# ConvFFN of a Trainium2 layer kernel: value and gate of a chunk in one PSUM bank, up-projection two chunks ahead

## The chip, the cores and the metric

One Trainium2 chip, all 8 cores, one launch. Each core computes 2048 tokens of the layer; nothing passes between cores. The metric is the device time in microseconds of the slowest core. Engines are named as in the profile: PE (TensorE, matmuls; PEld its weight loads), ACT (ScalarE), DVE (VectorE), POOL (GpSimd), SP (the queue that issues most DMAs).

## What is computed

A layer over x of 2 by 8192 tokens with 1024 features. A mixer (a gMLP branch and a bidirectional mLSTM branch) gives x1 after a LayerNorm; then comes the channel mixer, which is what this change is about:

```
h   = x1 * (1 + sc2) + sh2                    # per feature
a   = h @ w_up                                # 1024 -> 5376
a   = dwconv3(a) along rows of 64 tokens      # 3 taps and a bias per feature, no crossing of rows
val, gate = a[:2688], a[2688:]
f   = (silu(gate) * val) @ w_down             # 2688 -> 1024
out = LayerNorm(ALPHA * x1 + g2 * f)
```

## The kernel before

The program is written as a list of operations, each with its engine, the tiles it reads and the tiles it writes (`Prog.op`, L65). Operations of an engine run in the order in which they are written. From the tiles follow the waits: a reader waits for the last writer, a writer for the last writer and all readers since. PE does not wait for PE. There is one semaphore for each engine; of several operations of one engine that have to be waited for, the last one counts (L75 to L89).

The stages ahead of the FFN are, in order: weights and modulation, states of other segments (L410 to L479), projections of the core's own tokens (L521 to L657), the scan (L696 to L760), head norm, output projection and first LayerNorm (L838 to L892). PSUM is 8 banks of 512 fp32 columns, tiles PT[0] to PT[7] (L213 to L215); the scan names pairs of them PPT (L690, L691).

The FFN (L903 to L1015) takes the 16 token tiles of 128 in 8 pairs, `ip` = 0 to 7, of 256 tokens. w_up and w_down are in SBUF as bf16, partly loaded only while the FFN begins (L905, L907). For a pair:

- `ffn_loads` (L924) loads x1, two DMAs on SP; for the next pair it is called after chunk 2.
- `ffn_transposes` (L929): 16 transposes on PE (L936) into banks 2 to 5, 16 ACT operations (L940) that scale, shift and write h2T.
- `ffn_fcloop` (L944): 21 chunks `fc`. A chunk is 128 value features and the 128 gate features that belong to them.
  - `up(fc)`: 8 matmuls of 256 columns for the value into one bank, 8 for the gate into another (L954); banks 2 and 3 for even chunks, 4 and 5 for odd ones.
  - `ew(fc)`: for value and gate in turn, on ACT the centre tap with the bias, tcv = P * w1 + b (L966), and on DVE the left tap (L968) and the right tap (L970), both read from PSUM and added to tcv; then on ACT the silu of the gate (L973) and on DVE the product into gTf (L974), bf16.
  - `wd(fc)`: 4 matmuls of 512 columns (L982) that add to the accumulators in banks 0, 1, 6 and 7.
- `ffn_epilogue` (L996): DVE multiplies the accumulators by g2 (L1002) and adds ALPHA * x1 (L1004), then the LayerNorm (L813: statistics on DVE, Ln and Exp on ACT at L511 and L512, scaling at L819, two POOL operations) and the store.

After the chunks of a pair come the next pair's transposes and then the epilogue (L1011 to L1015). The order of the work in the chunk loop is written out by hand:

```
        up(0)
        for fc in range(NFC):
            if fc + 1 < NFC:
                up(fc + 1)
            ew(fc)
            wd(fc)
```

So PE's order is up(0), up(1), wd(0), up(2), wd(1), and so on. ACT's order in chunk fc is value pass, gate pass (L966 twice), silu; DVE's is L968, L970 for the value, L968, L970 for the gate, L974. There are 2 gTf buffers, 4 tcv buffers (2 for each parity of the chunk) and 2 sgl buffers.

Of the kernel before, what the change touches and what calls it, by code (L numbers as in the profile page):

```python
# [7 lines left out]
AF = mybir.ActivationFunctionType  # L8
ALU = mybir.AluOpType
# [16 lines left out]


class T:
    __slots__ = ("name", "w", "rs", "dsem", "dcnt")

    def __init__(self, name):
        self.name = name
        self.w = None
        self.rs = []
        self.dsem = None
        self.dcnt = 0
# [15 lines left out]
class Prog:  # L52
# [12 lines left out]
    def op(self, eng, fn, reads=(), writes=(), dma=None):  # L65
        o = Op(eng, fn, dma is not None)
        deps = []
        for t in reads:
            if t.w is not None:
                deps.append(t.w)  # L70
        for t in writes:
            if t.w is not None:
                deps.append(t.w)
            deps.extend(t.rs)
        best = {}  # L75
        for d in deps:
            if d.is_dma:
                key = ("dma", d.sem.num)
                if key not in best or d.val > best[key].val:
                    best[key] = d  # L80
            else:
                if eng == "pe" and d.eng == "pe":
                    continue
                key = ("eng", d.eng)
                if key not in best or d.idx > best[key].idx:
                    best[key] = d
        for d in best.values():
            o.deps.append(d)
# [81 lines left out]
def build_nc():  # L170
# [41 lines left out]

    PBALL = nc.alloc_psum_tensor("pball", [128, 4096], F32)  # L213
    PB = [PBALL[:, i * 512:(i + 1) * 512] for i in range(8)]
    PT = [T("pb%d" % i) for i in range(8)]  # L215

    cst = sb("cst", [128, 4, 128]); t_cst = T("cst")
    ident = cst[:, 0, :]; triU = cst[:, 1, :]; triL = cst[:, 2, :]; ones = cst[:, 3, :]
# [469 lines left out]
    dn = [sb("dn%d" % i, [128, 4]) for i in range(2)]; t_dn = [T("dn%d" % i) for i in range(2)]  # L688
    r4 = [sb("r4%d" % i, [128, 4]) for i in range(2)]; t_r4 = [T("r4%d" % i) for i in range(2)]
    PP = [PBALL[:, (2 + 2 * d) * 512:(4 + 2 * d) * 512] for d in range(2)]  # L690
    PPT = [T("pp0"), T("pp1")]  # L691
    h_first = [True] * NT

    vsd = [sb("vsd%d" % i, [128, 4, 129], BF16) for i in range(2)]; t_vsd = [T("vsd%d" % i) for i in range(2)]
# [215 lines left out]
    bcast_row(40, g2bc, t_g2bc, t_xt[0], xt[0][:])  # L910
    h2T_q = [ARENA[:, A_SP + 6144:A_SP + 6144 + 2048].rearrange("p (a b) -> p a b", a=8), PAb[:, 6144:8192].rearrange("p (a b) -> p a b", a=8)]
    t_h2T_q = [T("h2T0"), T("h2T1")]
    gTf = [ARENA[:, A_SP + 8192 + i * 256:A_SP + 8192 + (i + 1) * 256] for i in range(2)]; t_gTf = [T("gTf%d" % i) for i in range(2)]
    tcv = [sb("tcv%d" % i, [128, 256]) for i in range(4)]; t_tcv = [T("tcv%d" % i) for i in range(4)]
    sgl = [sb("sgl%d" % i, [128, 256]) for i in range(2)]; t_sgl = [T("sgl%d" % i) for i in range(2)]
    zt2 = sb("zt2", [128, D])
# [27 lines left out]
    def ffn_fcloop(ip):  # L944
# [1 line left out]
        h2T = h2T_q[q]; t_h2T = t_h2T_q[q]  # L946

        def up(fc):
            par = fc % 2
            for which in range(2):  # L950
                ch = fc + which * NFC
                pbk = 2 + 2 * par + which
                for k in range(8):
                    p.op("pe", lambda e, k=k, ch=ch, pbk=pbk: e.matmul(PB[pbk][:, 0:256], lhsT=w_up[:, k, ch * 128:(ch + 1) * 128], rhs=h2T[:, k, :],  # L954
                                                                      start=(k == 0), stop=(k == 7)), reads=[t_wup, t_h2T], writes=[PT[pbk]])

        def ew(fc):
            par = fc % 2
            for which in range(2):
                ch = fc + which * NFC  # L960
                pbk = 2 + 2 * par + which
                tb = 2 * par + which
                Pv = PB[pbk][:, 0:256]
                P3 = Pv.rearrange("p (r w) -> p r w", w=64)
                t3 = tcv[tb][:].rearrange("p (r w) -> p r w", w=64)
                p.op("act", lambda e, ch=ch, Pv=Pv, tb=tb: e.activation(out=tcv[tb][:], in_=Pv, func=AF.Identity, bias=fcb[:, ch:ch + 1], scale=fcw[:, ch, 1:2]),  # L966
                     reads=[PT[pbk], t_fcw, t_fcb], writes=[t_tcv[tb]])
# [6 lines left out]
            p.op("dve", lambda e: e.tensor_tensor(out=gTf[par], in0=tcv[tv][:], in1=sgl[par][:], op=ALU.mult),  # L974
                 reads=[t_tcv[tv], t_sgl[par]], writes=[t_gTf[par]])

        def wd(fc):
            par = fc % 2
            for tt in range(2):
                for hlf in range(2):  # L980
                    bk = ACC[tt][hlf]
# [140 lines left out]
```

How the kernel before makes its waits and increments, by code:

```python
        def run(e, eng):  # L121
            waited = {}
            for o in me.q[e]:
                for d in o.deps:
                    k = d.sem.num
                    if waited.get(k, 0) >= d.val:
                        continue
                    eng.wait_ge(d.sem, d.val)
                    waited[k] = d.val
                ins = o.fn(eng)
                if o.need_inc:
                    ins.then_inc(o.sem, 16 if o.is_dma else 1)
            if e == "sp":
                for t in me.dma_tiles.values():
                    eng.wait_ge(t.dsem, t.dcnt)
```

## Time and profile before

| | |
|---|---|
| median of 3 runs | 3078.11 us (3074.33 to 3084.19) |
| the profiled execution's own time | 3082.16 us |
| its span, slowest core (core 4) | 3080.6 us; all cores 3068.4 to 3080.6 us |
| mean granted TensorE clock | 0.724 to 0.727 of full on every core |
| busy over the span | PE 1648.6 us (54%), DVE 1252.6 (41%), ACT 1038.2 (34%), POOL 299.8 (10%) |

The table's last line is for the whole program; the parts of it have different limits, so a change in the FFN is read from the FFN's own stretch, which is the last 756 us. "PEclk" in the rows is the granted share of TensorE's clock: 1.00 is 2.4 GHz, 0.50 is 1.2 GHz. In a timeline row the first number is the start in us, the second the time from the first start to the last end of the merged instructions, then engine, line, operation, what it writes and reads, and the count; in brackets stand the engine's idle time before it and what ended that. Starts of instructions of one engine that follow each other can lie some 0.1 us ahead of the end of the one before, since the ends contain the pipeline.

### The profile page before, as it was taken

How to read it: one execution, taken by the hardware profiler on the slowest of the kernel's cores; microseconds unless marked ns; L12 is line 12 of the kernel's file. 1: busy time of each engine (PE TensorE's matmuls, PEld its weight loads, DVE VectorE, ACT ScalarE, POOL GpSimd, SP SyncE). 2: the span in 40 equal slices, each digit the busy share in tenths (PEclk: the TensorE clock that was granted, in tenths of full speed). 3: DMA queues.
4: the chain of work that ended last, by engine and by line, in shares of the span. 5: the costliest groups of instructions: out<-in, count | busy, mean ns of one | idle time of the engine just before them, and what ended most of it. 6: DMA issues, size and time to landing. Idle time of an engine off the chain costs nothing.

```text
span 3080.6 us, 35641 instructions; the slowest of 8 cores (3068.4 to 3080.6 us)
## 1 busy us (share of the span) xinstructions
PE 1648.6 (54%) x9830; PEld 964.2 (31%) x9830; DVE 1252.6 (41%) x3274; ACT 1038.2 (34%) x2314; POOL 299.8 (10%) x266
## 2 busy tenths in 40 slices
PE   4045966947934444545455332213321787777775
PEld 0022423514412233323333221101111555454443
DVE  0122132141132323232333456437750666666666
ACT  0124524505522323333333463001001444444443
POOL 0200020020020000000000000022220011111111
PEclk9566977968956666666666555656655998898888
DMA  8301201202101121212111200632226000000000
GB/s 197 47 25 42 71 10 53 68 1 62 49 21 51 42 66 41 63 42 65 45 59 42 38 1 1 136 89 82 82 72 139 6 28 28 28 28 28 28 15 15
DMA packets 99821, 154.29 MB, mean 50 GB/s; under 512 B 28189, under 2 KB 61085, under 8 KB 98602
## 3 DMA queue, kind: packets, MB, share of 16 engines
q1 hardware_dynamic: 87802, 126.86, 13.0%
q0 software_dynamic: 11824, 25.15, 5.2%
q8 instruction: 83, 1.36, 0.2%
q14 instruction: 112, 0.92, 0.1%
HBM read 147.78 MB, written 29.36 MB: 58 GB/s over the span
## 4 chain that ended last, share of the span: by engine, by line
DVE 27%; PE 27%; issue 15%; ACT 13%; DMA 13%; POOL 2%; DVEq 2%; ACTq 0%; SPq 0%; POOLq 0%
PE pball L440 9%; DVE s_tcv L968 5%; DMA s_arena<-w_down 3%; PE pball L447 3%; PE pball L635 3%; ACT s_tcv L966 3%; DVE s_tcv L970 3%; DMA s_xt<-x 3%; DMA s_arena<-w_in 3%; PE pball L533 2%; DMA s_arena<-w_up 2%; PE pball L321 2%; DVEq L128 2%; DVE s_arena L592 2%; ACT s_arena L326 1%
## 5 line engine op out<-in xcount | busy, mean ns | idle before, releaser
L326 ACT ACTIVATE s_arena<-pball,s_mod 128x128 bf16<-128x128 f32 x544 | 249.4, 460 | 161.2 <-PE pball L321 113.6
L440 PE MATMUL pball<-s_arena 128*128 128x512 bf16 x1248 | 287.8, 388 | 7.7 <-ACT s_arena L326 6.8
L982 PE MATMUL pball<-s_arena 128*128 128x512 bf16 x672 | 178.5, 389 | 124.7 <-DVE s_arena L974 103.2
L966 ACT ACTIVATE s_tcv<-pball,s_fcb,s_fcw 128x256 f32<-128x256 f32 x336 | 183.5, 555 | 77.3 <-PE pball L954 71.2
L445 DVE TENSOR_TENSOR s_arena<-pball,s_arena 128x512 bf16<-128x512 f32 x52 | 36.0, 692 | 425.5 <-ACT s_arena L444 329.8
L954 PE MATMUL pball<-s_arena 128*128 128x256 bf16 x1344 | 173.5, 287 | 61.1 <-DMA s_arena<-w_up 39.2
L968 DVE SCALAR_TENSOR_TENSOR s_tcv<-pball,s_fcw,s_tcv 128x252 f32<-128x252 f32 x336 | 159.7, 475 | 100.5 <-ACT s_tcv L966 93.9
L582 PE MATMUL pball<-s_arena 128*128 128x130 bf16 x1024 | 114.9, 285 | 154.2 <-DVE s_arena L592 152.0
L954 PE MATMUL pball<-s_pa,s_arena 128*128 128x256 bf16 x1344 | 173.9, 287 | 30.6 <-ACT s_pa L940 30.6
L970 DVE SCALAR_TENSOR_TENSOR s_tcv<-pball,s_fcw,s_tcv 128x252 f32<-128x252 f32 x336 | 161.1, 479 | 35.1
L440 PEld LDWEIGHTS pball<-s_arena 128*128 128x128 bf16 x1248 | 123.8, 100 | 152.0 <-issue 22.1
L954 PEld LDWEIGHTS pball<-s_arena 128*128 128x128 bf16 x1344 | 138.0, 103 | 101.9 <-issue 64.3
L321 PE MATMUL pball<-s_cst,s_xt 128*128 128x128 f32 x544 | 100.2, 340 | 128.0 <-DMA s_xt<-x 82.7
L954 PEld LDWEIGHTS pball<-s_pa,s_arena 128*128 128x128 bf16 x1344 | 138.4, 103 | 71.2 <-issue 33.6
L973 ACT ACTIVATE s_sgl<-s_tcv 128x256 f32<-128x256 f32 x168 | 70.0, 417 | 266.5 <-DVE s_tcv L970 266.5
L582 PEld LDWEIGHTS pball<-s_arena 128*128 128x128 bf16 x1024 | 90.5, 128 | 179.4 <-issue 179.3
L533 PE MATMUL pball<-s_arena 128*128 128x512 bf16 (+1 forms) x640 | 136.7, 375 | 0.0
L860 PE MATMUL pball<-s_cstb,s_arena 128*128 128x128 bf16 x128 | 16.2, 306 | 217.2 <-DVE s_arena L852 217.2
L974 DVE TENSOR_TENSOR s_arena<-s_tcv,s_sgl 128x256 bf16<-128x256 f32 x168 | 75.0, 446 | 113.7 <-ACT s_sgl L973 113.7
L982 PEld LDWEIGHTS pball<-s_arena 128*128 128x128 bf16 x672 | 55.2, 97 | 209.3 <-issue 170.8
L321 PEld LDWEIGHTS pball<-s_cst,s_xt 128*128 128x128 f32 x544 | 77.7, 175 | 135.8 <-issue 135.8
L357 ACT ACTIVATE s_arena<-pball,s_hmod 128x1 bf16<-128x1 f32 x96 | 33.9, 353 | 234.4 <-DVE s_hmod L350 218.3
(188 smaller groups left out, 2611.3 us busy)
## 6 DMA issues: line engine op xcount, KB each, us to landing
s_xt<-xo SPq DMA_DIRECT2D x48, 512.0 KB
s_xt<-x SPq DMA_DIRECT2D x32, 512.0 KB
s_pa<-w_ada SPq DMA_DIRECT2D x32, 512.0 KB, 5.0
s_arena<-w_up POOLq DMA_DIRECT2D x8, 1344.0 KB, 11.5
s_arena<-w_ada SPq DMA_DIRECT2D x4, 2048.0 KB, 18.2
x1s<-s_arena SPq DMA_DIRECT2D x16, 512.0 KB, 2.9
s_arena<-w_in POOLq DMA_DIRECT2D x8, 772.0 KB, 10.6
s_arena<-w_down POOLq DMA_DIRECT2D x21, 256.0 KB, 3.8
```

What stands on the lines that cost most here:

```text
L321: p.op("pe", lambda e, k=k, k4=k4, pbk=pbk: e.transpose(PB[pbk][:, k4 * 128:k4 * 128 + nrows], xt[xi][0:nrows, k * 128:(k + 1) * 128], ide ...
L326: p.op("act", lambda e, k=k, k4=k4, pbk=pbk: e.activation(out=hT[:, k, col0:col0 + nrows], in_=PB[pbk][:, k4 * 128:k4 * 128 + nrows], func ...
L440: p.op("pe", lambda e, i=i, j=j, k=k, n=n: e.matmul(PB[2][:], lhsT=hT[:, k, i * 128 + j:i * 128 + j + 128], rhs=Wk[:, j, k, :], start=(n = ...
L447: p.op("pe", lambda e, i=i, k=k: e.matmul(PB[3][:], lhsT=hT[:, k, 1 + i * 128:1 + (i + 1) * 128], rhs=w_in[:, k, vcol:vcol + 512], start=( ...
L533: p.op("pe", lambda e, k=k: e.matmul(PB[pbk][:, 0:n], lhsT=hT[:, k, 1 + i * 128:1 + (i + 1) * 128], rhs=w_in[:, k, c0:c0 + n], start=(k == ...
L582: p.op("pe", lambda e, k=k: e.matmul(PB[pbk][:, 0:130], lhsT=w_in[:, k, 1024 + hc * 128:1024 + (hc + 1) * 128], rhs=hT[:, k, i * 128:i * 1 ...
L635: p.op("pe", lambda e, k=k, h2=h2: e.matmul(PB[4][0:2, h2 * 128:(h2 + 1) * 128], lhsT=siluc[:, k, :], rhs=wa3[h2][:, k, :], start=(k == 0) ...
L954: p.op("pe", lambda e, k=k, ch=ch, pbk=pbk: e.matmul(PB[pbk][:, 0:256], lhsT=w_up[:, k, ch * 128:(ch + 1) * 128], rhs=h2T[:, k, :], start= ...
L966: p.op("act", lambda e, ch=ch, Pv=Pv, tb=tb: e.activation(out=tcv[tb][:], in_=Pv, func=AF.Identity, bias=fcb[:, ch:ch + 1], scale=fcw[:, c ...
L968: p.op("dve", lambda e, ch=ch, P3=P3, t3=t3, pbk=pbk, tb=tb: e.scalar_tensor_tensor(out=t3[:, :, 1:64], in0=P3[:, :, 0:63], scalar=fcw[:, ...
L970: p.op("dve", lambda e, ch=ch, P3=P3, t3=t3, pbk=pbk, tb=tb: e.scalar_tensor_tensor(out=t3[:, :, 0:63], in0=P3[:, :, 1:64], scalar=fcw[:, ...
L982: p.op("pe", lambda e, tt=tt, hlf=hlf, bk=bk: e.matmul(PB[bk][:], lhsT=gTf[par][:, tt * 128:(tt + 1) * 128], rhs=w_dn[:, fc, hlf * 512:(hl ...
```

## The change

A PSUM tile can now be marked as a bank (`T(name, True)`); all tiles of PSUM are. Who reads such a tile also waits for those that have read it since the last write on other engines. In the FFN, value and gate of a chunk are the two halves (256 columns each) of one bank, 2 + fc % 4, so four chunks have a bank each. Both ACT passes of a chunk are issued before its taps; on each engine's own queue the order of the elementwise operations stays what it was. The order of the loop is up(0), up(1), then for each chunk ew(fc), up(fc + 2), wd(fc). So PE's order is up(0), up(1), up(2), wd(0), up(3), wd(1), and so on. There are 3 gTf buffers.

```diff
 class T:
-    __slots__ = ("name", "w", "rs", "dsem", "dcnt")
-
-    def __init__(self, name):
+    __slots__ = ("name", "w", "rs", "dsem", "dcnt", "bank")
+
+    def __init__(self, name, bank=False):
         self.name = name
+        self.bank = bank
...
         for t in reads:
             if t.w is not None:
                 deps.append(t.w)
+            if t.bank:
+                deps.extend(r for r in t.rs if r.eng != eng)
...
-    PT = [T("pb%d" % i) for i in range(8)]
+    PT = [T("pb%d" % i, True) for i in range(8)]
...
-    PPT = [T("pp0"), T("pp1")]
+    PPT = [T("pp0", True), T("pp1", True)]
...
-    gTf = [... for i in range(2)]; t_gTf = [T("gTf%d" % i) for i in range(2)]
+    gTf = [... for i in range(3)]; t_gTf = [T("gTf%d" % i) for i in range(3)]
...
         def up(fc):
-            par = fc % 2
+            pbk = 2 + fc % 4
             for which in range(2):
                 ch = fc + which * NFC
-                pbk = 2 + 2 * par + which
                 for k in range(8):
-                    p.op("pe", ... e.matmul(PB[pbk][:, 0:256], ...
+                    p.op("pe", ... e.matmul(PB[pbk][:, which * 256:which * 256 + 256], ...
...
         def ew(fc):
             par = fc % 2
+            pbk = 2 + fc % 4
             for which in range(2):
                 ch = fc + which * NFC
-                pbk = 2 + 2 * par + which
                 tb = 2 * par + which
-                Pv = PB[pbk][:, 0:256]
+                Pv = PB[pbk][:, which * 256:which * 256 + 256]
+                p.op("act", ... e.activation(out=tcv[tb][:], in_=Pv, func=AF.Identity, ...
+            for which in range(2):
...
-                p.op("act", ... e.activation(out=tcv[tb][:], in_=Pv, func=AF.Identity, ...
                 p.op("dve", ... left tap ...
                 p.op("dve", ... right tap ...
...
-            p.op("dve", ... e.tensor_tensor(out=gTf[par], in0=tcv[tv][:], in1=sgl[par][:], ...
+            p.op("dve", ... e.tensor_tensor(out=gTf[fc % 3], in0=tcv[tv][:], in1=sgl[par][:], ...
...
         def wd(fc):
-            par = fc % 2
+            par = fc % 3
...
         up(0)
+        up(1)
         for fc in range(NFC):
-            if fc + 1 < NFC:
-                up(fc + 1)
             ew(fc)
+            if fc + 2 < NFC:
+                up(fc + 2)
             wd(fc)
```

## Rows read from the trace of the kernel before

**Rows 1.** Windows of core 4: the stages ahead of the FFN, and the FFN (engines' busy us, clock, DMA).
```profile
0.00:2324.60 2324.60, 1133.47 (x6348) 616.95 (x6349) 792.47 (x2322) 713.92 (x1634) 215.98 (x224) 0.68 0.21 56
2324.60:3080.60 756.00, 515.17 (x3484) 347.27 (x3482) 460.15 (x952) 324.26 (x680) 83.83 (x42) 0.86 0.11 31
```

**Rows 2.** Waits in the FFN's stretch: who for whom, us in total, times, longest.
```profile
PE pball L982 <- DVE s_arena L974: 103.2, 159, 5.1
...
DVE s_tcv L968 <- ACT s_tcv L966: 93.9, 17, 60.4
```

**Rows 3.** Timeline of one chunk in the middle of pair 2.
```profile
2618.11 0.42 ACT L973 ACTIVATE s_sgl<-s_tcv 128x256 f32<-128x256 f32 x1 [1.62 <-DVE s_tcv L970]
2618.43 1.16 ACT L966 ACTIVATE s_tcv<-pball,s_fcb,s_fcw 128x256 f32<-128x256 f32 x2
2618.63 0.43 DVE L974 TENSOR_TENSOR s_arena<-s_tcv,s_sgl 128x256 bf16<-128x256 f32 x1 [0.61 <-ACT s_sgl L973]
2619.08 0.48 DVE L968 SCALAR_TENSOR_TENSOR s_tcv<-pball,s_fcw,s_tcv 128x252 f32<-128x252 f32 x1
...
2619.20 1.02 PE L982 MATMUL pball<-s_arena 128*128 128x512 bf16 x4 [0.33 <-DVE s_arena L974]
...
2620.06 1.91 PE L954 MATMUL pball<-s_arena 128*128 128x256 bf16 x16
...
2621.21 0.42 ACT L973 ACTIVATE s_sgl<-s_tcv 128x256 f32<-128x256 f32 x1 [1.62 <-DVE s_tcv L970]
```

**Rows 4.** Timeline of the first chunks of pair 3, ACT and DVE.
```profile
2643.76 1.00 ACT L966 ACTIVATE s_tcv<-pball,s_fcb,s_fcw 128x256 f32<-128x256 f32 x2
...
2644.68 0.47 DVE L968 SCALAR_TENSOR_TENSOR s_tcv<-pball,s_fcw,s_tcv 128x252 f32<-128x252 f32 x1
...
2651.59 0.42 ACT L973 ACTIVATE s_sgl<-s_tcv 128x256 f32<-128x256 f32 x1 [2.16 <-DVE s_tcv L970]
...
2653.37 0.56 ACT L966 ACTIVATE s_tcv<-pball,s_fcb,s_fcw 128x256 f32<-128x256 f32 x1 [1.36 <-PE pball L954]
2654.03 0.48 DVE L968 SCALAR_TENSOR_TENSOR s_tcv<-pball,s_fcw,s_tcv 128x252 f32<-128x252 f32 x1 [1.50 <-ACT s_tcv L966]
...
2656.44 0.42 ACT L973 ACTIVATE s_sgl<-s_tcv 128x256 f32<-128x256 f32 x1 [1.26 <-DVE s_tcv L970]
```

**Rows 5.** Timeline, end of pair 2 (last silu, last down-projection), pair 3's first silu.
```profile
2627.41 0.42 ACT L973 ACTIVATE s_sgl<-s_tcv 128x256 f32<-128x256 f32 x1 [1.62 <-DVE s_tcv L970]
...
2628.50 1.02 PE L982 MATMUL pball<-s_arena 128*128 128x512 bf16 x4 [2.08 <-DVE s_arena L974]
...
2648.10 0.42 ACT L973 ACTIVATE s_sgl<-s_tcv 128x256 f32<-128x256 f32 x1
```

**Rows 6.** The same on core 7, end of pair 4 and pair 5's first silu.
```profile
2789.04 0.42 ACT L973 ACTIVATE s_sgl<-s_tcv 128x256 f32<-128x256 f32 x1 [1.62 <-DVE s_tcv L970]
...
2790.13 1.86 PE L982 MATMUL pball<-s_arena 128*128 128x512 bf16 x4 [2.08 <-DVE s_arena L974]
...
2811.01 0.42 ACT L973 ACTIVATE s_sgl<-s_tcv 128x256 f32<-128x256 f32 x1
```

**Rows 7.** Timelines of PE and ACT in pair 0, when w_down has landed.
```profile
2393.23 1.86 PE L982 MATMUL pball<-s_arena 128*128 128x512 bf16 x4 [21.50 <-DMA s_arena<-w_down]
2394.89 3.33 PE L954 MATMUL pball<-s_arena 128*128 128x256 bf16 x16
2398.05 1.03 PE L982 MATMUL pball<-s_arena 128*128 128x512 bf16 x4
...
2398.37 0.56 ACT L966 ACTIVATE s_tcv<-pball,s_fcb,s_fcw 128x256 f32<-128x256 f32 x1 [0.91 <-PE pball L954]
...
2403.30 0.42 ACT L973 ACTIVATE s_sgl<-s_tcv 128x256 f32<-128x256 f32 x1 [1.75 <-DVE s_tcv L970]
```

**Rows 8.** Windows: settled chunks of pair 0, and a stretch of the output projection.
```profile
2402.10:2460.30 58.20, 50.00 (x361) 34.06 (x359) 41.80 (x92) 25.55 (x55) 0.00 (x0) 1.00 0.00 1
...
2210.10:2216.80 6.70, 1.74 (x8) 0.59 (x6) 4.17 (x18) 0.42 (x2) 4.68 (x2) 1.00 0.12 46
```

More of the change, by code:

```diff
@@ L912, in build_nc @@
     t_h2T_q = [T("h2T0"), T("h2T1")]
-    gTf = [ARENA[:, A_SP + 8192 + i * 256:A_SP + 8192 + (i + 1) * 256] for i in range(2)]; t_gTf = [T("gTf%d" % i) for i in range(2)]
+    gTf = [ARENA[:, A_SP + 8192 + i * 256:A_SP + 8192 + (i + 1) * 256] for i in range(3)]; t_gTf = [T("gTf%d" % i) for i in range(3)]
     tcv = [sb("tcv%d" % i, [128, 256]) for i in range(4)]; t_tcv = [T("tcv%d" % i) for i in range(4)]
@@ L948, in up @@
         def up(fc):
-            par = fc % 2
+            pbk = 2 + fc % 4
             for which in range(2):
                 ch = fc + which * NFC
-                pbk = 2 + 2 * par + which
                 for k in range(8):
-                    p.op("pe", lambda e, k=k, ch=ch, pbk=pbk: e.matmul(PB[pbk][:, 0:256], lhsT=w_up[:, k, ch * 128:(ch + 1) * 128], rhs=h2T[:, k, :],
+                    p.op("pe", lambda e, k=k, ch=ch, which=which: e.matmul(PB[pbk][:, which * 256:which * 256 + 256], lhsT=w_up[:, k, ch * 128:(ch + 1) * 128], rhs=h2T[:, k, :],
                                                                       start=(k == 0), stop=(k == 7)), reads=[t_wup, t_h2T], writes=[PT[pbk]])
@@ L958, in ew @@
             par = fc % 2
+            pbk = 2 + fc % 4
             for which in range(2):
                 ch = fc + which * NFC
-                pbk = 2 + 2 * par + which
                 tb = 2 * par + which
-                Pv = PB[pbk][:, 0:256]
+                Pv = PB[pbk][:, which * 256:which * 256 + 256]
+                p.op("act", lambda e, ch=ch, Pv=Pv, tb=tb: e.activation(out=tcv[tb][:], in_=Pv, func=AF.Identity, bias=fcb[:, ch:ch + 1], scale=fcw[:, ch, 1:2]),
+                     reads=[PT[pbk], t_fcw, t_fcb], writes=[t_tcv[tb]])
+            for which in range(2):
+                ch = fc + which * NFC
+                tb = 2 * par + which
+                Pv = PB[pbk][:, which * 256:which * 256 + 256]
                 P3 = Pv.rearrange("p (r w) -> p r w", w=64)
                 t3 = tcv[tb][:].rearrange("p (r w) -> p r w", w=64)
-                p.op("act", lambda e, ch=ch, Pv=Pv, tb=tb: e.activation(out=tcv[tb][:], in_=Pv, func=AF.Identity, bias=fcb[:, ch:ch + 1], scale=fcw[:, ch, 1:2]),
-                     reads=[PT[pbk], t_fcw, t_fcb], writes=[t_tcv[tb]])
                 p.op("dve", lambda e, ch=ch, P3=P3, t3=t3, pbk=pbk, tb=tb: e.scalar_tensor_tensor(out=t3[:, :, 1:64], in0=P3[:, :, 0:63], scalar=fcw[:, ch, 0:1], in1=t3[:, :, 1:64],
@@ L973, in ew @@
             p.op("act", lambda e: e.activation(out=sgl[par][:], in_=tcv[tg][:], func=AF.Silu), reads=[t_tcv[tg]], writes=[t_sgl[par]])
-            p.op("dve", lambda e: e.tensor_tensor(out=gTf[par], in0=tcv[tv][:], in1=sgl[par][:], op=ALU.mult),
-                 reads=[t_tcv[tv], t_sgl[par]], writes=[t_gTf[par]])
+            p.op("dve", lambda e: e.tensor_tensor(out=gTf[fc % 3], in0=tcv[tv][:], in1=sgl[par][:], op=ALU.mult),
+                 reads=[t_tcv[tv], t_sgl[par]], writes=[t_gTf[fc % 3]])
         def wd(fc):
-            par = fc % 2
+            par = fc % 3
             for tt in range(2):
```

## The prediction

> **What bounds the kernel now.** I read the windows of the two parts of the program first. The change touches only the last one, the ConvFFN: 756.0 us of the span, where PE is busy 515 us, DVE 460 us and ACT 324 us [rows 1]. No engine is full, so the bound is a wait or a loop between engines. The table of waits in that part names two candidates: PE waits 103.2 us for the product L974 before its down-projection L982, and DVE waits for ACT before a tap L968, but in 17 places only, 60.4 us of that in one [rows 2]. A reader who stops here could take PE's 159 waits for the bound, as the change seems to.
>
> The timeline of one settled chunk decides it [rows 3]. Call the start of the silu s. At s+0.32 (2618.43) ACT begins the two centre-tap passes L966 of the next chunk, value and gate; they end at s+1.48. At s+0.52 DVE begins the product L974, at s+0.97 (2619.08) the value's first tap L968, directly behind it and with no idle, while ACT is still in its gate pass. The four tap operations then take 2.13 to the next silu (2621.21). So 0.52 + 0.45 + 2.13 = 3.10 us is a closed loop of ACT and DVE, whose only DVE idle is the 0.61 for the silu. PE needs 0.86 for its four L982 and 1.91 for sixteen L954, 2.77 in all, and sleeps 0.33. PE is not the bound: it follows the loop.
>
> **The change, part by part.**
>
> *The guard.* A PSUM tile marked as a bank makes a reader wait also for the earlier readers of other engines. Value and gate now lie in one bank and both ACT passes are issued ahead of the taps, so the value's first tap L968 waits for the end of the gate's pass L966. It is DVE's next instruction behind the product; behind it stand the other three taps and the next product, and the silu, the next passes and L982 wait for those. Before, it waited for the value's pass alone. I went through the other readers of PSUM tiles: where ACT and DVE read the same one (L444/L445, L515/L517, L585/L592, and the scan's L735/L752) the second needs a result of the first anyway, so the 2324.6 us ahead of the FFN [rows 1] get nothing, save semaphore work that I put at 0 to 1 us.
>
> *Its price.* The queue order of ACT stays: silu, value pass, gate pass. The passes can't start before s+0.32. Where neither waits for PE the pair lasts 1.00 (at 2643.76) [rows 4]; the 1.16 of the settled chunk [rows 3] holds a wait of the gate pass for its matmuls, which a chunk more of lead removes. From the end of an L966 to a tap that waited for it I take 0.10 (2653.37 + 0.56 to 2654.03) [rows 4]. The first tap then starts at s + 0.32 + 1.00 + 0.10 = s+1.42 in place of s+0.97; the product, over at s+0.97, is hidden under the passes. With the unchanged 2.13 the loop is 3.55 us, 0.45 more. Bounds of the pair: 1.00 and 1.16; I take 1.00 since its cause of waiting goes.
>
> *How often.* 168 chunks are 8 pairs of token tiles by 21. In pairs 1 to 7 the first two intervals between silus differ, 18 are settled; in pair 0, 17. That is 143 intervals by 0.45 = **+64.4 us**.
>
> *What the lead gives.* It shows only where PE is late. At the start of a pair PE runs at half clock, and the third chunk's value pass waits 1.36 for its matmuls, since they stand behind the first down-projection, which waits for the first product. Silu to silu there is 2651.59 to 2656.44, 4.85 us [rows 4]. With three up-projections ahead of the first L982 that interval is a settled 3.55: 7 by 1.30 = **-9.1 us**. Before that, the pair's first tap waits for the gate pass too (2643.76 + 1.00 + 0.10 = 2644.86 for 2644.68): 7 by 0.18 = **+1.3 us**. In pair 0 PE stands 21.50 us at L982 for w_down. The third chunk's elementwise work is then done in that time; after the landing PE does one down-projection and one up-projection, now the third chunk's, then the fourth's; its gate pass starts at 2398.37 [rows 7]. From there the fourth chunk's passes (1.00), the 0.10 and the taps (2.13) end at 2401.60, where its silu starts at 2403.30 now: **-1.7 us**.
>
> *The third gTf buffer, the four banks.* An up-projection waits for readers two chunks back or more, the product for a down-projection three back; both are long done. Nothing.
>
> *The end of a pair.* The last up-projection is now issued ahead of the third last down-projection. PE has then only 4 by L982 in each of two loops of 3.55, where it used to have an up-projection until the last one. Today the last L982 run at full clock after an idle 2.08 [rows 5]. On core 7 one pair's end met the half clock: its last four L982 took 1.86 us in place of 1.02, and from the last silu to the first of the next pair it was 21.97 us (2789.04 to 2811.01) for 20.69 [rows 5, 6]. The passes L940 in between are ACT's, start late by this and nothing takes it back. Bounds for 7 pairs: 0 and 7 by 1.28 = 9.0. With PE so thinly fed I take the upper, and 0.3 for the last pair, where only the epilogue hangs on it: **+9.3 us**.
>
> The sum is 64.4 - 9.1 + 1.3 - 1.7 + 9.3 = **+64.2 us**, so 3082.16 + 64.2 = 3146.4 for the profiled execution. That one lies 4.05 above the median of the three runs shown, 3078.11; against the median I forecast **3142 us**, 2.1% slower.
>
> **Rivals.**
>
> *PE is the bound and the lead pays (faster).* For it: PE is the busiest engine of the stage and waits for L974 in 159 places [rows 2], 0.33 each in settled chunks [rows 3]. Then two chunks of lead save up to 159 by 0.33 = 52 us and the 11 us at the starts: 3078 - 63 = 3015. It decides only if the ACT-DVE loop is shorter than PE's 2.77; the rows show it at 3.10 with no slack in DVE. Chance 0.03.
>
> *The guard doesn't bite.* If the gate pass were over by the end of the product, s+0.97, the loop would stay 3.10 and only the starts and ends would count: -11 to -2, 3067 to 3076. But two passes behind a silu can't end before s+1.32. Chance 0.02, half of it under the bound of 0.3%.
>
> *The clock falls inside the loop.* PE will be needed 2.77 of 3.55 us, 78% in place of 89%. At half clock a chunk costs PE 4.82 us (2393.23 to 2398.05) [rows 7], more than 3.55. If every second chunk ran so, 84 by 1.27 = 107 us more: 3249. Against it: the clock is granted in full over 58 us of settled chunks, and over another stretch where PE is busy 1.74 of 6.70 us [rows 8]. The Trainium skill ("TensorE: Matmul & The Clock Gate", on a second failure mode by cycling PSUM banks) tells of a kernel in which short idles between groups of matmuls made the clock swing between its levels; by that rule this rival would be the forecast, while the rows here bear it out only for gaps at the ends of pairs. Chance 0.05.
>
> *The pair stays at 1.16.* Then the loop is 3.71: 143 by 0.16 = 23 more, 3165. This lies in the range and belongs to the forecast.
>
> **The numbers.** Forecast 0.90, PE bound 0.03, no bite 0.02, clock 0.05. About 0.3%, 9 us, is what a measurement of this kernel tells from no change. Slower 0.90 + 0.05 = 0.95; the no-bite case is split between same and faster: same 0.01, faster 0.04. Range: down to 3125, which is no cost at the ends of pairs (-9) and some 8 us of today's odd longer intervals taken up; up to 3167, the pair at 1.16 and 2 us of scatter. Both rivals with another sign and the clock lie outside it; together they are 0.10.
>
> **What would show it.** The settled silu-to-silu interval at 3.55; L968 of the value waiting for L966 in nearly all 168 chunks, starting 0.10 behind the gate pass; DVE idle ahead of it of some 0.45; PE idle ahead of L982 up from 0.33 to about 0.8; the interval at the start of a pair without its 4.85; the stages ahead of the FFN unchanged at 2324.6; a half clock at the last L982 of a pair. An interval of 3.10 or less would make the prediction wrong, a clock below 1.00 in mid-pair would make it too low.

## The result, and the profile after

The changed kernel is slower, as forecast: 1.0209 of the kernel before, 95% interval 1.0176 to 1.0241. The median of its nine runs is 3161.35 us (3138.05 to 3223.27), that of the kernel before 3082.54 us in ten; in some runs of either a die ran at a lower clock and was over 1% longer than the other, and the ratio leaves those out; the changed kernel's other runs lie at 3138 to 3161 us. The profiled execution took 3140.01 us, with a span of 3138.4 us on core 2. The forecast was 3142 us, range 3125 to 3167.

First the windows of core 2, the slowest: the stages ahead of the FFN, the FFN, and 50 us of settled chunks in pair 1.

```profile
0.00:2298.50 2298.50, 1127.02 (x6326) 612.05 (x6326) 792.44 (x2322) 712.87 (x1632) 215.30 (x223) 0.68 0.20 55
2298.50:3138.40 839.90, 532.11 (x3504) 360.57 (x3504) 460.85 (x954) 309.63 (x682) 84.01 (x43) 0.85 0.12 32
...
2490.00:2540.00 50.00, 38.78 (x280) 26.37 (x280) 31.39 (x71) 18.40 (x42) 0.00 (x0) 1.00 0.00 1
```

The cut between the two parts is the memset of the second fence (L921 before, L924 after), at 2298.47 here and at 2308.15 on core 4 of the kernel before. The FFN takes 839.9 us where it took 3080.6 - 2308.15 = 772.4 us. DVE's busy time in it is the same as in [rows 1] to a microsecond, so no operation has become slower: what is added is idle time. The stage is also the better yardstick of the two. Its start lies anywhere between 2286 and 2308 us on the cores of both profiles, while its length varies little (medians of 8 cores 773.7 and 839.7 us, ranges 770.6 to 776.4 and 838.5 to 841.0). The difference is 66.0 us; the working gave 64.2. The profiled execution as a whole grew by less, 3140.01 - 3082.16 = 57.9 us, and lies below the 3146.4 of the working, since the FFN began 8 us earlier in it (median of the cores 2292.6 for 2300.7). That is most likely scatter: in the profile of an experiment that leaves those stages as they were ("before, passes ahead" below) it began at 2291.4. The last window shows the clock at 1.00 among settled chunks with PE busy 78%.

The waits of this stretch (from 2324.6 us on), to be held against [rows 2]:

```profile
PE pball L988 <- DVE s_arena L980: 164.8, 150, 6.5
DVE s_tcv L974 <- ACT s_tcv L966: 156.4, 157, 63.5
```

The changed kernel's lines: L956 up-projection, L966 centre passes, L974 and L976 taps, L979 silu, L980 product, L988 down-projection, L939 transposes, L943 their evictions. The first tap waited for ACT 17 times; it does 157 times now. And PE, for which the lead was made, waits longer for the product, not shorter.

A settled chunk on the timeline, to be held against [rows 3]:

```profile
2611.54 0.42 ACT L979 ACTIVATE s_sgl<-s_tcv 128x256 f32<-128x256 f32 x1 [2.23 <-DVE s_tcv L976]
2611.86 1.00 ACT L966 ACTIVATE s_tcv<-pball,s_fcb,s_fcw 128x256 f32<-128x256 f32 x2
2612.06 0.42 DVE L980 TENSOR_TENSOR s_arena<-s_tcv,s_sgl 128x256 bf16<-128x256 f32 x1 [0.61 <-ACT s_sgl L979]
...
2612.63 1.02 PE L988 MATMUL pball<-s_arena 128*128 128x512 bf16 x4 [0.78 <-DVE s_arena L980]
2612.97 0.48 DVE L974 SCALAR_TENSOR_TENSOR s_tcv<-pball,s_fcw,s_tcv 128x252 f32<-128x252 f32 x1 [0.48 <-ACT s_tcv L966]
...
2615.10 0.42 ACT L979 ACTIVATE s_sgl<-s_tcv 128x256 f32<-128x256 f32 x1 [2.23 <-DVE s_tcv L976]
```

Silu at 2611.54, the pair of passes from 2611.86 to 2612.86, the first tap at 2612.97, 1.43 behind the silu where it was 0.97, then 2.13 to the next silu: 3.56 us. DVE's new idle of 0.48 and PE's of 0.78 stand in the brackets.

The end of pair 2 and the start of pair 3, ACT and PE of core 2, to be held against [rows 4, 5]. The first fence is ACT's timeline, the second PE's.

```profile
2639.99 0.42 ACT L979 ACTIVATE s_sgl<-s_tcv 128x256 f32<-128x256 f32 x1 [2.23 <-DVE s_tcv L976]
2643.89 8.71 ACT L943 ACTIVATE s_pa<-pball,s_mod 128x128 bf16<-128x128 f32 x16 [3.49 <-PE pball L939]
...
2662.13 0.42 ACT L979 ACTIVATE s_sgl<-s_tcv 128x256 f32<-128x256 f32 x1
...
2665.68 0.42 ACT L979 ACTIVATE s_sgl<-s_tcv 128x256 f32<-128x256 f32 x1 [2.23 <-DVE s_tcv L976]
...
2669.24 0.42 ACT L979 ACTIVATE s_sgl<-s_tcv 128x256 f32<-128x256 f32 x1 [2.23 <-DVE s_tcv L976]
```

```profile
2633.97 1.02 PE L988 MATMUL pball<-s_arena 128*128 128x512 bf16 x4 [0.78 <-DVE s_arena L980]
2637.52 1.86 PE L988 MATMUL pball<-s_arena 128*128 128x512 bf16 x4 [2.53 <-DVE s_arena L980]
2641.07 1.86 PE L988 MATMUL pball<-s_arena 128*128 128x512 bf16 x4 [1.69 <-DVE s_arena L980]
```

The last two down-projections take 1.86 us instead of 1.02, after idle times of 2.53 and 1.69, and the granted clock from the first of them on is half:

```profile
2637.52:2643.00 5.48, 3.79 (x10) 1.32 (x11) 3.24 (x7) 0.65 (x2) 0.00 (x0) 0.50 0.00 0
```

In the kernel before, ACT got its first transposes after 2.23 us of idle, on core 4 at the same end of a pair:

```profile
2630.06 8.71 ACT L940 ACTIVATE s_pa<-pball,s_mod 128x128 bf16<-128x128 f32 x16 [2.23 <-PE pball L936]
```

Now it gets them 1.26 later (3.49 of idle), and from the last silu to the first of the next pair it is 22.14 us for 20.69. Then the third chunk's silu follows at the settled distance (2665.68 to 2669.24), with no trace of the 4.85. The terms that the prediction had for the start and the end of a pair are both there; pair 0 follows further down.

### The profile page after: what moved, and what is told of

Read it like the earlier page. It is cut to its first block, busy times and chain, and to the rows that moved or that the text cites. A ratio compares the mean times of both kernels' runs of the same rounds, so it can differ in the third digit from the quotient of the medians.

```text
span 3138.4 us, 34962 instructions; the slowest of 8 cores (3126.1 to 3138.4 us)
## 1 busy us (share of the span) xinstructions
PE 1659.1 (53%) x9830; PEld 972.6 (31%) x9830; DVE 1253.3 (40%) x3274; ACT 1022.5 (33%) x2314; POOL 299.3 (10%) x266
## 4 chain that ended last, share of the span: by engine, by line
PE 31%; DVE 26%; ACT 14%; DMA 12%; issue 12%; POOL 2%; DVEq 1%; ACTq 0%; SPq 0%; POOLq 0%
PE pball L443 9%; PE pball L956 4%; ACT s_tcv L966 3%; DVE s_tcv L976 3%; DMA s_arena<-w_down 3%; PE pball L450 3%; PE pball L638 3%; DVE s_tcv L974 3%; DMA s_xt<-x 3%; PE pball L988 3%; PE pball L536 3%; DMA s_arena<-w_in 2%; DMA s_arena<-w_up 2%; PE pball L324 2%; DVE s_arena L595 2%
## 5 line engine op out<-in xcount | busy, mean ns | idle before, releaser
L443 PE MATMUL pball<-s_arena 128*128 128x512 bf16 x1248 | 285.9, 387 | 7.7 <-ACT s_arena L329 6.8
L988 PE MATMUL pball<-s_arena 128*128 128x512 bf16 x672 | 187.3, 404 | 185.2 <-DVE s_arena L980 164.8
L974 DVE SCALAR_TENSOR_TENSOR s_tcv<-pball,s_fcw,s_tcv 128x252 f32<-128x252 f32 x336 | 159.6, 475 | 158.1 <-ACT s_tcv L966 156.4
L956 PE MATMUL pball<-s_arena 128*128 128x256 bf16 x1344 | 170.5, 285 | 60.3 <-DMA s_arena<-w_up 40.5
L979 ACT ACTIVATE s_sgl<-s_tcv 128x256 f32<-128x256 f32 x168 | 69.9, 416 | 360.7 <-DVE s_tcv L976 360.6
L956 PE MATMUL pball<-s_pa,s_arena 128*128 128x256 bf16 x1344 | 172.3, 286 | 27.8 <-ACT s_pa L943 27.8
L966 ACT ACTIVATE s_tcv<-pball,s_fcb,s_fcw 128x256 f32<-128x256 f32 x336 | 168.4, 551 | 53.9 <-PE pball L956 53.9
L976 DVE SCALAR_TENSOR_TENSOR s_tcv<-pball,s_fcw,s_tcv 128x252 f32<-128x252 f32 x336 | 161.2, 480 | 36.2 <-DVE s_tcv L974 1.4
L956 PEld LDWEIGHTS pball<-s_arena 128*128 128x128 bf16 x1344 | 137.1, 102 | 98.6 <-issue 63.5
L956 PEld LDWEIGHTS pball<-s_pa,s_arena 128*128 128x128 bf16 x1344 | 137.6, 103 | 66.5 <-issue 29.9
L988 PEld LDWEIGHTS pball<-s_arena 128*128 128x128 bf16 x672 | 57.1, 99 | 275.2 <-issue 238.9
L980 DVE TENSOR_TENSOR s_arena<-s_tcv,s_sgl 128x256 bf16<-128x256 f32 x168 | 74.1, 441 | 113.1 <-ACT s_sgl L979 113.1
```

What stands on the lines that cost most here:

```text
L443: p.op("pe", lambda e, i=i, j=j, k=k, n=n: e.matmul(PB[2][:], lhsT=hT[:, k, i * 128 + j:i * 128 + j + 128], rhs=Wk[:, j, k, :], start=(n = ...
L956: p.op("pe", lambda e, k=k, ch=ch, which=which: e.matmul(PB[pbk][:, which * 256:which * 256 + 256], lhsT=w_up[:, k, ch * 128:(ch + 1) * 12 ...
L988: p.op("pe", lambda e, tt=tt, hlf=hlf, bk=bk: e.matmul(PB[bk][:], lhsT=gTf[par][:, tt * 128:(tt + 1) * 128], rhs=w_dn[:, fc, hlf * 512:(hl ...
```

## The experiments

The reason on trial is the guard's wait inside a closed loop of ACT and DVE; its rivals are PE as the bound, the new order by itself, reads from one bank that are slower by themselves, and the clock. The numbers of each run are read in the same way. "Interval" is silu to silu in settled chunks, "gap" is last silu to the next pair's first, on core 4, the commonest of the seven (or their range); "FFN" is from the second fence to the end, median of the 8 cores of the profiled execution.

```
kernel                          FFN us   interval        gap     ratio to before (95%)
before                           773.7   3.10            20.69   1
changed                          839.7   3.56            22.16   1.0209 (1.0176-1.0241)
one bank, old order              859.4   3.56/3.65       20.90   1.0283 (1.0223-1.0342)
banks apart, new order           766.8   3.10            21.97   0.9991 (0.9953-1.0030)
passes ahead of the silu         753.7   2.98            22.14   0.9918 (0.9872-0.9965)
changed, PE fed at the ends      831.8   3.55            20.88   1.0186 (1.0129-1.0242)
value pass twice                 952.6   4.21            22.80   1.0543 (1.0411-1.0675)
before, passes ahead             991.4   4.47            22.0    1.0676 (1.0545-1.0807)
product late, two ahead          781.9   2.61/3.95       21-23.4 1.0023 (0.9980-1.0065)
the same, fed                    795.6   2.61/3.95       22.8    1.0087 (1.0067-1.0107)
passes ahead, fed                743.5   2.98            20.90   0.9898 (0.9881-0.9915)
product late, three ahead        662.3   2.61            21.00   0.9617 (0.9602-0.9632)
the same, fed                    674.4   2.61            22.75   0.9668 (0.9646-0.9691)
```

**Only the bank and the guard.** The order of before, one chunk of lead, on the changed kernel.

```diff
         up(0)
-        up(1)
         for fc in range(NFC):
+            if fc + 1 < NFC:
+                up(fc + 1)
             ew(fc)
-            if fc + 2 < NFC:
-                up(fc + 2)
             wd(fc)
```

> The changed kernel with the loop order of before: up(0), then up(fc + 1), ew(fc), wd(fc), so one chunk of lead; the shared bank and its guard stay. Theory (the guard makes the ACT-DVE loop longer): the settled silu-to-silu interval is at least 3.55 us, not 3.10. With one chunk of lead PE's matmuls of the chunk after next are over at s + 1.10 + 0.86 + 1.91 = s + 3.87, and the value pass now waits for the gate's matmuls too, so the interval may be up to 3.63. At the start of a pair the second interval is 4.85 + 0.97 = 5.8 us, since the passes stand behind both halves. The ends of pairs have the clock of before: about 20.9 us from the last silu to the next pair's first. Time 3145 to 3165 us, above the changed kernel. Rival (the guard costs nothing, the new order itself is what costs): 3.10 us intervals and about 3080 us. Rival (PE is the bound and the lead pays): the intervals are those of PE, 3.10 or more, and the kernel lies above 3078 only by what the starts cost, some 7 us.

ACT's timeline at the start of a pair:

```profile
2652.60 0.42 ACT L979 ACTIVATE s_sgl<-s_tcv 128x256 f32<-128x256 f32 x1 [2.23 <-DVE s_tcv L976]
2655.30 1.02 ACT L966 ACTIVATE s_tcv<-pball,s_fcb,s_fcw 128x256 f32<-128x256 f32 x2 [2.28 <-PE pball L956]
2658.56 0.42 ACT L979 ACTIVATE s_sgl<-s_tcv 128x256 f32<-128x256 f32 x1 [2.23 <-DVE s_tcv L976]
```

The interval at the start is 2658.56 - 2652.60 = 5.96 us here (5.8 expected; 5.67 to 6.55 in the seven pairs), and the gaps between pairs have their old length but for 0.2 us, the first tap's wait. The settled interval is 3.56 and 3.65 in turn. So bank and guard alone cost all that the changed kernel costs and more, and the new order gives some 20 us of it back (859.4 to 839.7). The rival in which the order is what costs falls. The runs' median, 3172.55 us, lies a little above what was expected.

**Only the order.** Value and gate in banks of their own; two chunks share each bank, and all else is the changed kernel.

```diff
         def up(fc):
-            pbk = 2 + fc % 4
+            co = (fc // 2) % 2 * 256
             for which in range(2):
+                pbk = 2 + 2 * (fc % 2) + which
...
-                    ... PB[pbk][:, which * 256:which * 256 + 256] ...
+                    ... PB[pbk][:, co:co + 256] ...
```

> The changed kernel with value and gate of a chunk in banks of their own (two chunks share a bank, value with value, gate with gate); guards, two gate and value passes ahead of the taps, three gTf buffers and the order of the loop stay. The gate pass no longer touches the bank from which the value's first tap reads. Theory: the wait of that tap for the gate pass is gone, the settled interval is 3.10 us again; PE's up(fc + 2) now waits for the taps of chunk fc, which ends 1.91 us later at s + 1.91, in time. The starts of pairs keep the gain of the lead (no interval of 4.85). Time 3066 to 3080 us. Rival (what costs is the order of the passes or PE's thin feeding, not the guard): intervals of 3.5 us or more and 3130 to 3145 us. Rival (PE is the bound): intervals under 3.10.

```profile
2580.50 0.42 ACT L982 ACTIVATE s_sgl<-s_tcv 128x256 f32<-128x256 f32 x1 [1.77 <-DVE s_tcv L979]
2580.82 1.01 ACT L968 ACTIVATE s_tcv<-pball,s_fcb,s_fcw 128x256 f32<-128x256 f32 x2
2581.02 0.43 DVE L983 TENSOR_TENSOR s_arena<-s_tcv,s_sgl 128x256 bf16<-128x256 f32 x1 [0.61 <-ACT s_sgl L982]
2581.47 0.48 DVE L977 SCALAR_TENSOR_TENSOR s_tcv<-pball,s_fcw,s_tcv 128x252 f32<-128x252 f32 x1
...
2583.60 0.42 ACT L982 ACTIVATE s_sgl<-s_tcv 128x256 f32<-128x256 f32 x1 [1.77 <-DVE s_tcv L979]
```

In this timeline the first tap (L977) starts at 2581.47 directly behind the product, while the pair of passes lasts until 2581.83. That is the chunk of before again, 3.10 us, and 73 us of FFN less than with the shared bank. The order with its lead is worth 7 us of FFN (773.7 to 766.8), below what the totals can tell: the ratio is 0.9991.

**The wait doubled.** The value's centre pass twice, with the same result.

```diff
             for which in range(2):
...
-                p.op("act", ... centre pass ...
+                for twice in range(2 - which):
+                    p.op("act", ... centre pass ...
```

> The changed kernel with the value's centre pass issued twice on ACT (the same result twice), so the guard's wait is longer by one pass. Theory (silu, both passes, guard, taps are one closed loop with no slack): every settled interval grows by the start-to-start time of a pass, 0.45 us, to 4.00 us; the time grows by 8 by 20 by 0.45 = 72 us less some slack, about 3205 to 3215 us. Rival (something else sets the 3.56, as PE or the banks): the interval grows by less than 0.2 us and the time stays under 3175 us.

```profile
2649.04 0.42 ACT L980 ACTIVATE s_sgl<-s_tcv 128x256 f32<-128x256 f32 x1 [2.23 <-DVE s_tcv L977]
2649.36 1.66 ACT L967 ACTIVATE s_tcv<-pball,s_fcb,s_fcw 128x256 f32<-128x256 f32 x3
...
2651.12 0.48 DVE L975 SCALAR_TENSOR_TENSOR s_tcv<-pball,s_fcw,s_tcv 128x252 f32<-128x252 f32 x1 [1.14 <-ACT s_tcv L967]
...
2653.25 0.42 ACT L980 ACTIVATE s_sgl<-s_tcv 128x256 f32<-128x256 f32 x1 [2.23 <-DVE s_tcv L977]
```

The passes last 1.66 instead of 1.00, and the interval grows by the same 0.65, from 3.56 to 4.21 (2649.04 to 2653.25): there is no slack in the loop. The size was mis-set in the expectation (3205 to 3215 us, for 3257.91). Two passes into different tiles start 0.45 apart; two into the same tile wait for each other, which the program asks for on ACT, and cost 0.66.

**The guard covered.** Bank, guard and lead as in the changed kernel; ACT does the centre passes of chunk fc + 1 ahead of the silu of chunk fc.

```diff
+        centre(0)
         for fc in range(NFC):
-            ew(fc)
+            taps(fc)
+            if fc + 1 < NFC:
+                centre(fc + 1)
+            silu(fc)
+            product(fc)
```

> The changed kernel with shared bank, guard and lead as they are; only ACT's order is changed: both centre passes of chunk fc + 1 stand ahead of the silu of chunk fc. They then run beside the taps of chunk fc, and the guard's wait is over before DVE comes to it. Theory: the loop is taps 2.13, silu 0.52, product 0.45, that is 3.10 us; the guard is free where it is covered. Ends of pairs as in the changed kernel (22.15 us). Time 3070 to 3082 us. Rival (reads of ACT and DVE from halves of one bank, or the bank layout for PE, are slower by themselves): intervals stay near 3.5 us. Rival (PE is the bound once the guard is covered): 2.77 us and about 3030 us.

```profile
2662.70 0.42 ACT L986 ACTIVATE s_sgl<-s_tcv 128x256 f32<-128x256 f32 x1 [0.92 <-DVE s_tcv L980]
2663.22 0.43 DVE L991 TENSOR_TENSOR s_arena<-s_tcv,s_sgl 128x256 bf16<-128x256 f32 x1 [0.61 <-ACT s_sgl L986]
2663.57 0.47 DVE L978 SCALAR_TENSOR_TENSOR s_tcv<-pball,s_fcw,s_tcv 128x252 f32<-128x252 f32 x1
2663.74 1.02 ACT L966 ACTIVATE s_tcv<-pball,s_fcb,s_fcw 128x256 f32<-128x256 f32 x2 [0.62 <-DVE s_arena L991]
...
2665.69 0.42 ACT L986 ACTIVATE s_sgl<-s_tcv 128x256 f32<-128x256 f32 x1 [0.93 <-DVE s_tcv L980]
```

The shared bank costs nothing here: the taps take what they took, so the rival of slower reads falls. The interval is even 2.98 and not 3.10, for the tap starts 0.35 behind the product and not 0.45. The likely reason, which no run tests by itself: the product's wait for the silu covers the passes, which now stand ahead of that silu on ACT, and DVE has no wait of its own left between the two. That made 3055.72 us where 3070 to 3082 were expected.

**Is the lead needed for that?** The same edit of ACT's order on the kernel before.

> The kernel before (a bank each for value and gate, one chunk of lead, no guard) with the same edit of ACT's order alone: the centre passes of chunk fc + 1 ahead of the silu of chunk fc. It asks whether the shared bank and the second chunk of lead are needed for that gain. Theory: the passes of chunk fc + 1 end by s(fc) + 2.05 with one chunk of lead, later than the taps could start (s + 0.87), so the interval is that of the chain down-projection, up-projection, passes, taps over two chunks: 2.95 to 3.10 us; starts of pairs keep their 4.85. Time 3055 to 3080 us. Rival (the gain came from the order alone): 2.98 us and 3055 us. Rival (lead is what mattered all along): 3.10 us or more and 3078 us or above.

```profile
2648.12 0.40 ACT L984 ACTIVATE s_sgl<-s_tcv 128x256 f32<-128x256 f32 x1
2648.63 0.43 DVE L985 TENSOR_TENSOR s_arena<-s_tcv,s_sgl 128x256 bf16<-128x256 f32 x1 [2.10 <-ACT s_sgl L984]
...
2649.20 1.02 PE L993 MATMUL pball<-s_arena 128*128 128x512 bf16 x4 [1.70 <-DVE s_arena L985]
...
2650.06 1.91 PE L954 MATMUL pball<-s_arena 128*128 128x256 bf16 x16
...
2652.13 0.56 ACT L964 ACTIVATE s_tcv<-pball,s_fcb,s_fcw 128x256 f32<-128x256 f32 x1 [0.31 <-PE pball L954]
2652.59 0.40 ACT L984 ACTIVATE s_sgl<-s_tcv 128x256 f32<-128x256 f32 x1
```

The theory and the first rival failed by far: 4.47 us an interval, 3297.12 us. The second rival (3.10 us or more) is met in its letter, but it foresaw neither the size nor the loop. The rows give the loop that I had overlooked. The silu now stands behind the next chunk's passes, these wait for its up-projection, that stands behind the down-projection, and this waits for the product of the silu before: 2648.12, product 2648.63, L993 at 2649.20, L954 at 2650.06, gate pass at 2652.13, silu at 2652.59. With one chunk of lead the edit is harmful, with two it is the gain of the run before. The lead is worth next to nothing by itself (0.9991 above) and is what makes the better order possible.

**The clock at the ends.** The changed kernel with 16 unread matmuls ahead of each of the last two down-projections.

```diff
             if fc + 2 < NFC:
                 up(fc + 2)
+            else:
+                feed(fc)
             wd(fc)
```

> The changed kernel with PE kept fed at the end of a pair: 16 matmuls of 256 columns more, of the last chunk's weights into a bank that nobody reads, ahead of each of the last two down-projections (they add work and change no result). Theory (the half clock at the end of a pair costs 1.28 us a pair): the last L988 and the transposes run at full clock, last silu to next first silu is 22.15 - 1.28 = 20.87 us, the settled interval stays 3.56, and the time is 8 to 9 us below the changed kernel, about 3131 us. Rival (the added 1.46 us at the ends is something else, as the wait of the next pair's first tap): the gap stays 22.1 us and the time at 3140 us or above.

```profile
2638.90 0.42 ACT L979 ACTIVATE s_sgl<-s_tcv 128x256 f32<-128x256 f32 x1 [2.23 <-DVE s_tcv L976]
...
2639.99 1.02 PE L988 MATMUL pball<-s_arena 128*128 128x512 bf16 x4 [0.78 <-DVE s_arena L980]
...
2641.55 2.66 ACT L943 ACTIVATE s_pa<-pball,s_mod 128x128 bf16<-128x128 f32 x5 [2.23 <-PE pball L939]
```

The last L988 is back at 1.02 us and the gap at 20.88 us, as expected to 0.01; the FFN is 7.9 us shorter. In the total this is inside the scatter (median 3142.44 us, the interval of its ratio overlaps that of the changed kernel). The 1.28 us at each end is the clock, then, and the other 0.2 the next pair's first tap, which the run with the old order shows too (20.90, with its ends at full clock). The same feeding on the run with the passes ahead took its gaps from 22.14 to 20.90 and the FFN from 753.7 to 743.5, median 3049.66 us (3043 to 3049 expected):

> The run with the passes ahead (settled interval 2.98 us, median 3055.7) with PE kept fed at the end of a pair by 16 unread matmuls ahead of each of the last two down-projections, which took 1.28 us from each gap between pairs in the changed kernel. Theory: the gap from the last silu to the next pair's first goes from 22.15 to 20.88 us, the interval stays 2.98, 9 us less: 3043 to 3049 us. Rival (with 2.98 us an interval PE has no room for the added matmuls): gaps as before and no gain.

**What stands next.** DVE's product behind the next chunk's taps, so that DVE doesn't wait for the silu; a third pair of tcv buffers goes with it.

```diff
+        centre(0)
+        taps(0)
         for fc in range(NFC):
-            ew(fc)
+            if fc + 1 < NFC:
+                centre(fc + 1)
+            silu(fc)
+            if fc + 1 < NFC:
+                taps(fc + 1)
+            product(fc)
```

> As the run with the passes ahead, and DVE's product of chunk fc stands behind the taps of chunk fc + 1; three tcv pairs instead of two. DVE no longer waits for the silu. Theory (the ACT-DVE loop was the bound, PE's 2.77 us a chunk stands next): DVE needs about 2.5 us a chunk, the settled interval falls to PE's 2.77 to 2.80 us, PE's idle ahead of the down-projection is gone; the time is 143 by 0.2 = 29 us below the run with the passes ahead (3050 to 3056), 3020 to 3030 us. Rival (DVE's taps are themselves slower beside ACT's reads, or another loop takes over): 2.9 us or more, 3040 us or above.

```profile
2647.83 1.02 PE L999 MATMUL pball<-s_arena 128*128 128x512 bf16 x4 [1.18 <-DVE s_arena L991]
...
2648.69 1.91 PE L956 MATMUL pball<-s_pa,s_arena 128*128 128x256 bf16 x16
...
2650.76 1.02 ACT L966 ACTIVATE s_tcv<-pball,s_fcb,s_fcw 128x256 f32<-128x256 f32 x2 [2.62 <-PE pball L956]
```

The rival came true: 2.61 and 3.95 us in turn in most pairs, 3.28 on average, 3085.38 us where 3020 to 3030 were expected. It is the loop of the run on the kernel before, one chunk longer: a late product holds a down-projection, that holds an up-projection, and ACT's passes wait 2.62 us for it at the head of the queue. Feeding made this worse (3099.16 us), by more than its rival allowed. On core 4 only the first two ends had met the half clock (gaps of 23.17 and 23.38), the others ran at full clock with gaps of 21.0 to 21.3 and one of 23.07. Fed, all of them ran at full clock, and yet the gaps were 22.7 to 23.1 and one 24.8: the added matmuls stand ahead of down-projections whose products are ready.

> The run before with PE kept fed at the end of a pair by 16 unread matmuls ahead of each of the last two down-projections. Theory (the clock at the end of a pair costs 1.28 us and gets lost with two loops of thin feeding): the gap from the last silu to the next pair's first falls by 0 to 1.3 us against the run before, since with a PE-bound loop the added 1.91 us delay the last down-projections by part of what the clock gives; time 0 to 9 us below it. Rival: PE is so full that the added matmuls cost more than the clock gives, up to 8 us more.

With three chunks of lead, which the four banks allow, that loop opens:

```diff
         up(0)
         up(1)
+        up(2)
...
-            if fc + 2 < NFC:
-                up(fc + 2)
+            if fc + 3 < NFC:
+                up(fc + 3)
```

> The run with the late product had two intervals in turn, 2.61 and 3.95 us: ACT waited up to 2.62 us for PE, since the up-projection whose passes stand at the head of ACT's queue stood behind a down-projection that waits for the late product. Here the up-projection runs three chunks ahead (the four banks allow it), all else as there. Theory: that wait goes, and PE's own 0.86 + 1.91 = 2.77 us a chunk is the bound in settled chunks; 143 by (3.28 - 2.77) = 73 us less than with two chunks ahead, 3010 to 3030 us. Rival (the loop of product, down-projection, up-projection and passes still closes too early): intervals that still alternate, mean over 3.0 us, 3050 us or more. Rival (the granted clock falls under a full PE): intervals above 2.9 with a clock below 1.00 in settled chunks.

A window of settled chunks of core 4, columns as in [rows 1], then two rows of its timeline:

```profile
2670.00:2700.00 30.00, 29.79 (x227) 22.43 (x230) 24.82 (x58) 14.86 (x34) 0.00 (x0) 1.00 0.01 2
```

```profile
2697.65 1.91 PE L956 MATMUL pball<-s_arena 128*128 128x256 bf16 x16
...
2699.40 1.03 PE L999 MATMUL pball<-s_arena 128*128 128x512 bf16 x4
```

PE is busy 29.79 of 30 us at full clock, now the bound in fact. Its chunk is 2.61 us and not 2.77: the 1.91 of sixteen L956 reaches to the end of the last one, and the L999 behind it starts after 1.75 (2697.65 to 2699.40) when nothing is waited for. The median is 2962.21 us, ratio 0.9617, far under the 3010 to 3030 expected. 143 by 0.16 = 23 us of that are PE's shorter chunk. As much again came at the starts of pairs, which the expectation left out: on core 4 the second interval of pairs 1 to 7 went from between 4.05 and 6.56 us to between 2.33 and 2.76. This version beats both kernels, the changed one by 1.0209 - 0.9617, 5.9% of the time of before. Feeding its ends costs instead of giving, since its last down-projections ran at full clock anyway and the added matmuls only delay them (gap 22.75 for 21.00, FFN 12 us longer, 2980.29 us; the theory failed, and the rival had 10 us at most):

> The run with three chunks ahead, with the same feeding at the ends of pairs. Theory: there PE is full until its last up-projection, the last three down-projections follow each other with gaps of some 1.5 us, so the clock holds through part of the ends already: 0 to 8 us less than without the feeding. Rival: the added 1.91 us stand ahead of down-projections that could start at once, 0 to 10 us more.

## Why the prediction was right, and where it missed

- **The bound.** Right: the closed loop of ACT and DVE. PE's 159 waits in [rows 2] were its consequence. Doubling the wait moved the interval by all of it.
- **The price of the guard.** 3.55 us foretold, 3.56 measured. Over the 143 settled intervals 64.4 us were foretold; on core 4 they went from 447.1 to 511.5 us in all, 64.3 more. The odd longer intervals of before, which the lower end of the range let go, gave way to others of some 3.91, one among the settled intervals of each of pairs 1 to 7. The pair of passes did fall to 1.00 once PE was further ahead. With separate banks and all else the same, the interval was 3.10.
- **What the lead gives.** The 4.85 at the start of a pair became 3.56; over the seven pairs of core 4 this interval fell from 33.6 to 25.3 us, 8.3 less for 9.1 foretold, since it was 4.53 to 4.96 before and once 3.93 now. The one before it, which I took as unchanged at 3.50, is 3.56 to 3.97, 0.95 us more in the seven together. In pair 0 on core 2 the fourth chunk's silu comes 2392.27 - 2384.49 = 7.78 us behind the first down-projection, where it came 2403.30 - 2393.23 = 10.07 behind it [rows 7]: 2.3 us gained, 1.7 foretold: PE's first up-projection took 2.77 us there for 3.33, as its clock rose sooner.
- **The ends.** 1.28 + 0.18 = 1.46 us a pair foretold, 1.45 measured on core 2 (22.14 for 20.69), and by the feeding the larger part is the clock's. That it would come at all seven ends was a choice from one row of core 7. It held: the last four L988 ran at half clock at every end on all eight cores (1.86 or 1.87 us; of one group only three matmuls are in the trace, 1.48). But on cores 0, 3, 5 and 7 some of the ends before (1 to 4 of 7) had been slow already, L982 of 1.04 to 1.86 us, so the change cost less there: the seven gaps together grew by 10.0 us on core 0 and by 12.2 on core 4, for 10.3 foretold.
- **Missed.** One gap of the seven, between pairs 3 and 4, is 24.2 us, 2.07 more than the usual one; it is told below. And PE's need was set at 2.77 us a chunk, which is 2.61: the sum took the down-projection from start to start (0.86) and the up-projection to its end (1.91), where from start to start it is 1.75. It decided nothing here, but the rival that rests on it was priced too low.
- **The rivals.** PE as the bound and the guard without bite did not come; the clock did not fall in settled chunks (1.00 in the third window). The Trainium skill ("TensorE: Matmul & The Clock Gate", on a second failure mode by cycling PSUM banks) would have made that the forecast; in this kernel the clock stayed at 1.00 through PE's idle of 0.78 us in every 3.56, and at the ends of pairs it fell to 0.50.
- Beside the guard itself, the Trainium skill ("PSUM — Partial Sum Buffer", on bank collisions) says that two engines must not access one bank at the same time and that software has to keep them apart. No run here shared a bank without the guard, so what would happen then was not tried. That keeping them apart costs time only where the wait is in the loop is what the runs add.

## What to carry to other kernels

Before a queue is given more lead, find the loop: follow one settled iteration round from an operation to itself and see which engine has no slack; the table of waits names the engine that suffers, not the one that binds. Two results that are read by two engines at the same time belong in banks of their own, or their readers must be ordered so that the wait falls beside other work. Lead and reordering go together: the same edit of ACT's order cost 218 us of the FFN with one chunk of lead (773.7 to 991.4) and gained 86 with two (839.7 to 753.7), and the late product needed three.

## What the runs showed of the hardware beside that

POOL and DVE kept each other waiting in the epilogue. First DVE's scaling, then POOL's addition, each at a usual start of a pair (about 2645 us) and at pair 4 (about 2739 us), on core 4 of the changed kernel:

```profile
2645.10 0.81 DVE L822 TENSOR_SCALAR s_pa<-s_pa,s_mv,s_rstd 128x1024 f32<-128x1024 f32 x1 [0.75 <-ACT s_rstd L515]
...
2739.20 2.72 DVE L822 TENSOR_SCALAR s_pa<-s_pa,s_mv,s_rstd 128x1024 f32<-128x1024 f32 x1 [0.75 <-ACT s_rstd L515]
```

```profile
2645.27 2.85 POOL L825 TENSOR_TENSOR s_zt<-s_zt,s_arena 128x1024 f32<-128x1024 f32 x1
...
2739.02 2.35 POOL L825 TENSOR_TENSOR s_zt<-s_zt,s_arena 128x1024 f32<-128x1024 f32 x1
```

Usually DVE's scaling starts 0.17 ahead of POOL's addition, takes 0.81, and POOL's takes 2.85 for its usual 2.35. At pair 4 POOL started 0.18 ahead; its addition took 2.35, and DVE's scaling 2.72, with the first tap of the pair behind it: 2.63 us after the start of the scaling for the usual 0.92, 1.71 more, which with the 0.35 by which DVE was late makes the gap's 2.07. Whoever comes first keeps the other out until it is done, as the Trainium skill has it of the port pair that VectorE and GpSimd share ("SBUF — State Buffer", on the two separate sides). The trace agrees, 1.9 us for DVE once on this core, but not to the tenth: the scaling ended 0.55 us behind POOL's addition, less than the 0.81 that it takes alone. The same 2.07 us stands at the same pair with the old order (22.96 for 20.90) and with the fed ends (22.95 for 20.88). What made DVE late by 0.35 us at that pair alone, an idle of 0.46 us between two operations of its statistics, stays open.

The half clock came at the ends of pairs. Of the last two down-projections, with idle times of 2.53 us ahead of one and 1.69 (or 2.54, where the one before ran at full clock) ahead of the other, the last ran at half clock each time, the one before it in some pairs at half, in others at full clock or in between (1.02 to 1.87 us). With 16 matmuls in each idle time it did not come (last L988 of 1.02 us on core 4).
